# The odd value-page units move from GpSimd's DMA queue to the sync queue

### What does this kernel compute?

```python
phys = jax.vmap(lambda pt, pg: pt[pg])(page_table, ip // PAGE_SIZE)
v_sel = jnp.where(sel, cache_v[phys, off], gather_rows(v, inew).astype(cache_v.dtype))
...
s = jnp.where(valid[:, :, None, None, :], s, -jnp.inf)
p = jax.nn.softmax(s, axis=-1).astype(v_sel.dtype)
o = jnp.einsum('bqgrk,bqkgd->bqgrd', p, v_sel)
```

### What does the change do?

All units are issued from the sync queue, in the order of their use. The loop on GpSimd that issued the odd ones is taken out. The waits of each unit, its slot and its bytes stay as they were. Chunk 61 now comes between units 3 and 4, where it came behind unit 4.

```diff
                 if i == 29:
                     load_value_unit(sp, SPE, 0)
+                if i == 30:
+                    load_value_unit(sp, SPE, 1)
                 if i == 31:
                     load_value_unit(sp, SPE, 2)
+            load_value_unit(sp, SPE, 3)
+            load_chunk(61)
             load_value_unit(sp, SPE, 4)
-            load_chunk(61)
+            load_value_unit(sp, SPE, 5)
             sp.wait_ge(g_free, 4 * (SL_V + 1))
             sp.dma_start(vT_out, v_t[:]).then_inc(v_out, 16)
             for f, units in TURN:
@@ -422,14 +426,13 @@
                     load_chunk(f + RING)
                 for u in units:
                     if u > 1:
-                        if u % 2 == 0:
-                            load_value_unit(sp, SPE, u + 4)
+                        load_value_unit(sp, SPE, u + 4)
             for i in range(3 * NH):
                 f, units = FILL[i]
                 if f is not None:
                     load_chunk(f + RING)
                 for u in units:
-                    if u + 4 < 32 and u % 2 == 0:
+                    if u + 4 < 32:
                         load_value_unit(sp, SPE, u + 4)
...
-            for u in range(1, 32, 2):
-                load_value_unit(pool, PL, u)
```

### What does the profiler show before the change?

How to read it: one execution, slowest core, us unless ns; L and a number is a source line. 1 busy time by engine, 2 the same in 40 slices (tenths; PEclk the granted TensorE clock), 3 DMA queues, 4 the chain that set the end, 5 groups by cost and what they waited for, 6 DMA issues and landing times.

```text
span 1343.4 us, 25439 instructions
## 1 busy us (share of the span) xinstructions
PE 1311.8 (98%) x9748; PEld 1217.0 (91%) x9748; DVE 767.9 (57%) x1263; ACT 598.5 (45%) x966; POOL 167.8 (12%) x281
## 2 busy tenths in 40 slices
PE   9999999999999999999999999999999999999995
PEld 9988766776659899999999999999999999999995
DVE  5657877774326586556556556655655545443434
ACT  4443332343323485455455455546445333333434
POOL 4510000022210041001001000100100500000002
PEclk9999999999979999999999999999999999999998
DMA  8868799989976445555555655555555655555552
GB/s 275 233 208 310 256 378 380 282 291 323 357 267 188 141 156 161 171 170 154 176 160 156 174 169 154 175 161 157 172 170 160 193 161 164 159 164 158 169 159 72
DMA packets 98987, 271.50 MB, mean 202 GB/s; under 512 B 13129, under 2 KB 21394, under 8 KB 98738
## 3 DMA queue, kind: packets, MB, share of 16 engines
q1 hardware_dynamic: 82978, 221.86, 53.6%
q10 hardware_dynamic: 8464, 28.88, 6.4%
q0 software_dynamic: 7424, 19.15, 4.0%
HBM read 264.66 MB, written 5.18 MB: 201 GB/s over the span
## 4 chain that ended last, share of the span: by engine, by line
PE 91%; DMA 3%; DVE 3%; SPq 1%; issue 1%; ACT 1%; ACTq 0%; DVEq 0%
PE G L467 27%; PE G L468 27%; PE G L469 26%; PE A L820 2%; DMA k_ring<-in_kT_cache 2%; PE A L635 1%; SPq L309 1%; DMA v_ring_p<-in_v_cache 1%; DVE w_lo L1432 1%; PE A L735 1%; PE A L651 0%; SPq L288 0%; PE A L917 0%; DMA raw<-in_w_iq 0%; DVE z L1839 0%
## 5 line engine op out<-in xcount | busy, mean ns | idle before, releaser
L1432 DVE TENSOR_TENSOR w_lo<-raw,w_hi 128x1024 fp32r<-128x1024 f32 x353 | 433.6, 1229 | 413.8 <-ACT w_hi L1079 412.7
L1079 ACT ACTIVATE w_hi<-raw 128x1024 fp32r<-128x1024 f32 x353 | 372.7, 1056 | 511.5 <-PE G L469 454.3
L467 PE MATMUL G<-x_hi,w_hi 128*128 128x290 f32 (+1 forms) x1856 | 557.8, 301 | 4.0 <-DVE w_lo L1432 1.9
L468 PE MATMUL G<-x_lo,w_hi 128*128 128x290 f32 (+1 forms) x1856 | 552.6, 298 | 0.0
L469 PE MATMUL G<-x_hi,w_lo 128*128 128x290 f32 (+1 forms) x1856 | 549.3, 296 | 0.0
L467 PEld LDWEIGHTS G<-x_hi,w_hi 128*128 128x128 f32 x1856 | 349.7, 188 | 12.1 <-issue 10.9
L468 PEld LDWEIGHTS G<-x_lo,w_hi 128*128 128x128 f32 x1856 | 351.3, 189 | 0.2
L469 PEld LDWEIGHTS G<-x_hi,w_lo 128*128 128x128 f32 x1856 | 349.4, 188 | 0.0
L467 PE MATMUL G<-h_hi,w_hi 128*128 128x288 f32 x704 | 208.8, 297 | 0.0
L468 PE MATMUL G<-h_lo,w_hi 128*128 128x288 f32 x704 | 207.7, 295 | 0.0
L469 PE MATMUL G<-h_hi,w_lo 128*128 128x288 f32 x704 | 207.1, 294 | 0.0
(11 more groups left out here) (306 smaller groups left out, 1144.7 us busy)
## 6 DMA issues: line engine op xcount, KB each, us to landing
raw<-in_w_up SPq DMA_DIRECT2D x176, 512.0 KB, 3.6
raw<-in_w_down SPq DMA_DIRECT2D x88, 512.0 KB, 3.6
k_ring<-in_kT_cache SPq DMA_DIRECT2D x128, 256.0 KB, 5.2
raw<-in_w_in ACTq DMA_DIRECT2D x48, 512.0 KB, 5.1
raw<-in_w_out SPq DMA_DIRECT2D x32, 512.0 KB, 6.0
v_ring_x<-in_v_cache POOLq DMA_DIRECT2D x44, 256.0 KB, 5.9
v_ring_p<-in_v_cache SPq DMA_DIRECT2D x32, 256.0 KB, 4.6
v_ring_x<-in_v_cache SPq DMA_DIRECT2D x28, 256.0 KB, 3.8
```

The costliest lines, as they stand in the source:

```text
L467: pe.matmul(out, hi, xh, start=start, stop=False)
L468: pe.matmul(out, hi, xl, start=False, stop=False)
L1079: act.activation(w_hi[:, c, 0:width], raw[:, c, 0:width], ACT.Copy).then_inc(hi_done, 1)
L1432: dve.tensor_tensor(w_lo[:, c, 0:width], raw[:, c, 0:width], w_hi[:, c, 0:width].bitcast(f32), ALU.subtract).then_inc(lo_done, 1)
```

### What were the times without the change?

| | us |
|---|---|
| timed runs | 1334.69, 1334.51, 1341.88 (median 1334.69) |
| profiled execution, its own time | 1345.05 |
| span of the profiled execution | 1343.4 |
| TensorE matmuls busy | 1311.8 (98%) |
| VectorE busy | 767.9 (57%) |
| ScalarE busy | 598.5 (45%) |
| GpSimd busy | 167.8 (12%) |
| mean granted TensorE clock | 0.988 |

### Faster or slower?

Change in run time: +0.35%.

The changed kernel takes 1340.38 us (median of 20 executions, 1335.84 to 1350.84), the kernel before 1335.14 us beside it (1332.35 to 1343.59). The ratio is 1.0035, with a 95% interval of 1.0020 to 1.0051: slower by about 0.35%, some 5 us.

A forecast was written before the change was run, and what follows sets the result against it. The prediction took TensorE as the bound between about 256 and 390 us and the median as free of unit 30's stall, so removing it gains nothing: 1334.7 + 0 = about 1335 us, range 1330 to 1345 us.

The forecast's parts named there:

- About 1335 us, no change: Whole kernel: 1334.7 + 0 = about 1335 us; chance of staying within 1%: 0.89.
- covered by a ring four units deep: Sync queue's bursts: value units issued some us later, but the ring of four units covers the lateness.
- 1.5 + 1.9 us a unit: Sync queue: each value unit takes about 1.5 us of page numbers and 1.9 us of issue.
- 44 us of new work against 48.4 us of the queue's waits: Sync queue: 13 more units take 44 us, against 48.4 us it waits for TensorE, leaving it nearly full.
- Unit 30 in time: Near 386 us: without unit 31 competing, unit 30 should land by about 386 us, just in time.
- the late arrival that cost 1.9 us and the clock: At 386.6 us: TensorE waits 1.9 us, then half clock costs some 6.5 us; about 8 us in the profiled execution.
- a median holds no such stall: Three timed runs: the 7 us between them is taken for unit 30's stall; the median lacks it, gain 0.
- The way to the slower side: Sync queue issues units late in two places; TensorE stalls and drops its clock, 2 x 7 us, about 1349 us; chance 0.09.

### Why was the prediction right or wrong?

**The measured time and its main cause.** The change made the kernel 0.35% slower, 1340.38 us against 1335.14 us. The cause is the sync queue's own time: with all units in it, a unit of four pages costs it 1.54 us to read the page numbers and 1.89 us to issue, and the weight chunks in between another 0.17 us, together at least 3.60 us, where TensorE uses a unit each 3.50 us. Over twelve units in the trace the queue took 3.83 us a unit, its waits taken off. So the weight chunks in this queue leave it late, and TensorE waits for work that depends on them. With constants in place of the page numbers, and all else as in the changed kernel, the time was 1333.07 us, a ratio of 0.9965 to the kernel before. With the chunks issued from ScalarE's queue the ratio was 0.9985 (1336.02 us); with constants and eight numbers read for each unit, 4.73 us a unit in the trace, it was 1.0197 (1366.38 us).

**"About 1335 us, no change": within the stated range of 1330 to 1345 us, but the likeliest case missed by 5 us.** It is the width of the range that holds the measured time; no step of the sum leads to it. The step that failed is that units issued late in a nearly full queue are "covered by a ring four units deep", so that nothing else suffers. The units are covered: in the changed kernel's trace TensorE waits 0.4 us for a value page. What that ring doesn't cover are the weight chunks, which stand in the same queue behind the units. Chunk 70 came so late that ScalarE waited 5.92 us for it, the prompt's softmax stood in order behind it, TensorE waited 2.84 us, and its clock went to half, 1.2 GHz, for about 10 us.

**The load of the queue: rightly sized per unit, wrongly weighed.** The prediction had 1.5 + 1.9 us a unit; 1.54 + 1.89 us were measured. It set 44 us of new work against 48.4 us of the queue's waits and read a small reserve. A total of waits is the wrong yardstick. With the chunks counted, the stretch that binds needs at least 3.60 us a unit where TensorE gives 3.50 us, and a reserve at one end of a stretch doesn't help the other. The queue's waits did fall nearly as far as foreseen, to 9.9 us, but only 0.3 us of them lie between 320 and 375 us. With constants as addresses and the four numbers still read, the queue waited as little, 9.7 us, and the kernel was not slowed (1334.56 us, ratio 0.9956).

**Unit 30 in time: so in the one trace, and by luck in part.** This unit, the last but one, was to come without the late arrival that cost 1.9 us and the clock; the changed kernel's trace shows 0.4 us and the clock at full there (1.00). But the queue had caught up by then: the stall and the half clock had held TensorE up, and the queue waited 3.6 us for it at 373 us. In two other kernels with all units in the sync queue, traced without that respite, unit 30 was late again: by 1.66 us with some chunks issued earlier, and by 1.93 us, with the clock at half behind it, with the page numbers of two units read at once. So one queue alone doesn't bring it in time; with constants, where the queue has room, it came in time. That a median holds no such stall, so that its removal gains nothing, was a guess from three times. With constants as page numbers, where the traced execution has no wait for a value page, all 12 executions lay between 1332.20 and 1335.48 us, while those of the kernel before beside it went from 1333.08 to 1343.71 us. That fits a gain of some 4 us in the median from removing it, where the queue has room, but the single executions have no trace, so it is argued and not shown.

**The way to the slower side: the right kind, another road, a smaller price.** The prediction named a queue nearly full and blocked in order, two stalls with a drop of the clock each, 1349 us. The traced execution has two stalls, of 0.98 and 2.84 us, but for the softmax, and the clock fell behind the second alone. The waits in order were not the cost: the kernel before with the odd units' waits added to its sync queue took 1336.01 us, ratio 0.9992 (0.9971 to 1.0013).

**One queue for all transfers is not slower.** The pages landed 3.9 to 4.0 us after their issue in the changed kernel (medians of 285 to 400 us), and from the sync queue before in 3.8 to 4.3 us. The Trainium skill, on the page "DMA: Bandwidth & Descriptors", section "Issuing engines are not separate DMA queues", says that starting DMAs on several engines saves only the time on the sequencer, "which is usually small relative to the DMA itself". The first half agrees with this case's traces. The second half agrees for one page, whose issue takes 0.33 us beside some 4.0 us to land. But landings overlap and the work of one queue does not: a unit of four pages takes 3.43 us of the queue, and what decided the time was that, with the chunks, beside TensorE's 3.50 us.

**What stays open.** That TensorE's pace is the exact edge isn't shown: no kernel lies between 3.43 us a unit in the trace (1334.56 us) and 3.69 us (page numbers read for two units at once, 1343.40 us). How much of the latter's loss is the late unit 30 and how much the chunks isn't shown either. The kernel with the chunks elsewhere has a queue as slow, 3.72 us, and loses nothing (1336.02 us), so the pace matters for what stands in the queue behind the units; but ScalarE issued the chunks earlier there, too. Why the queue takes 3.83 us a unit and not the 3.60 us of the sum is open: single issues are longer at times, one of them 1.21 us where 0.33 us is usual. That the queue's time per unit decides, with the chunks in it, is shown on either side, by 3.43 us (1334.56 us) and 4.73 us (1366.38 us).

### What carries over to other kernels?

Before issues are gathered on one queue, add up what one unit costs that queue (reads of addresses, every DMA's issue, whatever else stands there) and hold it against the pace at which the unit is used, in the stretch that binds; a sum of 3.60 us against 3.50 us lost time here, one of 3.32 us did not. Such a sum of the shortest pieces comes out low: the traces had 3.83 and 3.43 us. A full queue hurts first the work without a deep buffer that stands in it, here the weight chunks, and the stall shows on a third engine under another name, here as TensorE's wait for a softmax. If a queue is short of time, take work out of it; another order in it only moved the lateness (1339.88 us).

### What did the runs show of the hardware that was not expected?

- Reading page numbers into the sync engine's registers costs by the number, with little saved by reading more at once: four take 1.38 us and eight 2.62 us when nothing uses them, (2.62 - 1.38) / 4 = 0.31 us each.
- A DMA with its address in a register costs the sync queue a little more than one with a fixed address: 1.89 against 1.77 us for four pages.
- Queue time has no price until the queue is full: page numbers read for odd units too, some 13 x 1.5 us, changed the kernel before by a ratio of 1.0007 (0.9984 to 1.0030).
- The length of an idle time alone didn't settle whether the clock fell. TensorE's idle time of 2.02 us at 118 us stands in the traces of the changed kernel and of the one with the table's pages as constants; the granted clock from 118 to 120 us was 0.50 in the first and 1.00 in the second.
